# The first key unit of both cross attentions in seven half-size products, its weight sums by negated copies and adding copies

## The edit

The first key unit goes through `cross_columns` as "k0", in seven products in the order 1, 2, 5, 6, 7, 4, 3. Its weights are laid out by quarters in memory. The four weight sums are made by ScalarE, which copies quarters with the sign turned or kept, and by DMAs of GpSimd's queue that add one quarter to another in SBUF. They are issued during the attention heads of the mixer before. The four memory sums move ahead of the residual additions in the first layer, and behind the last four heads' pairs in the second. VectorE collects the blocks of k0 around `sum_pairs`. Some semaphores are merged.

```diff
+                if which == "k0":
+                    place["2"], begins, order = (1, 1), "126", "1256743"
+                for x in order:
...
+                    if which == "k0" and x in "5764":
+                        pe.wait_ge(key_weights_added, 128 * layer + 32 * ("5764".index(x) + 1))
...
             def cross(layer):
-                columns(f"xk{layer}_0_", raw, ready=lambda k: pe.wait_ge(mn_ready, 9 * layer + k + 1), banks=(5, 6))
+                cross_columns(layer, "k0", (5, 6, 7))
                 norm_of_sum(f"xa{layer}")
                 cross_columns(layer, "k", (4, 7, 5))
...
         @block.gpsimd
         def _(pool):
+            def add_key_weights(layer):
+
+                w11, w12, w21, w22 = key_quarters(layer)
+                for n, (dst, src, copied_) in enumerate(((kw[0], w12, 1), (w12, w22, 4), (kw[1], w12, 2), (kw[2], kw[1], 3))):
+                    pool.wait_ge(key_weights_copied, 4 * layer + copied_)
+                    if n:
+                        pool.wait_ge(key_weights_added, 128 * layer + 32 * n)
+                    for e in range(2):
+                        nc.gpsimd.dma_start(dst[half(e)].rearrange("p a b -> p (a b)"), src[half(e)].rearrange("p a b -> p (a b)"),
+                                            accum_op=ALU.add).then_inc(key_weights_added, 16)
...
+            def copy_key_weights(layer, first_, last_):
+
+                w11, w12, w21, w22 = key_quarters(layer)
+                u = plan[3][layer]
+                for n in range(first_, last_):
+                    if n == 0:
+                        act.wait_ge(loaded[slot_of[u]], 16 * nth[u])
+                    if n == 3:
+                        act.wait_ge(key_weights_added, 128 * layer + 32)
+                    dst, src, scale = ((kw[0], w11, -1.0), (kw[1], w11, 1.0), (kw[2], w21, -1.0), (w12, w12, -1.0))[n]
+                    fn(dst, src, ACT.Copy, scale=scale).then_inc(key_weights_copied, 1)
...
             def cross(layer, added):
                 if layer == 0:
                     root("mem")
+                first_block(layer, "k0")
                 pair_squares(added)
-                for j in range(2):
-                    copy(f"xk{layer}_0_{j}", kT[:, 2 * j:2 * j + 2, :], pairs)
...
+            def key_weights_behind(i):
+
+                if i == 4:
+                    act.wait_ge(rot_ready, 7)
+                    copy_key_weights(1, 0, 2)
+                if i == 5:
+                    copy_key_weights(1, 2, 4)
...
             for c in range(DC):
                 V.scalar_tensor_tensor(raw(c), memT[:, c, :], col("mem_norm0", c), rs[:, :], ALU.mult, ALU.mult).then_inc(mn_ready, 1)
+            for n in range(1, 5):
+                memory_sum(0, n)
             add("abo")
 
             def cross(layer):
                 dve.wait_ge(g16_ready, 1)
-                dve.wait_ge(mn_ready, 9 * layer + 8)
                 for x in (1, 2, 3):
-                    row_sum(layer, "k", x)
                     weight_sum(layer, "k", x)
+                block_22(layer, "k0")
                 sum_pairs(f"xa{layer}")
                 weight_sum(layer, "k", 4)
-                row_sum(layer, "k", 4)
+                block_21(layer, "k0")
+                block_11_of_first_keys(layer)
+                block_12(layer, "k0")
...
+            def block_11_of_first_keys(layer):
+
+                b = after_product(layer, "k0", "3")
+                c11 = block_of(layer, "k0")[0]
+                V.tensor_tensor(c11, c11, product_of(b, 1), ALU.add)
+                V.memset(spare[:, 0:1], 0.0).then_inc(freed[fillings[f"xk0{layer}_0"][0]], 1)
...
+            def behind_cd(i):
+
+                rotate_sliding(i)
+                if i >= 4:
+                    memory_sum(1, i - 3)
```

More of the change, by code:

```diff
@@ L119, in dense_units @@
     units = []
+    by_quarters = []
     def unit(w, r0, nr, c0, ncol):
@@ L138, in dense_units @@
             matrix(a["cd_w_out"])
+        by_quarters.append(len(units))
         matrix(a["xa_w_kv"][layer], 2 * D)
@@ L162, in dense_units @@
     matrix(a["w_o_2"])
-    return units, ada_units, gates_at
+    return units, ada_units, gates_at, by_quarters
 def program(nc, a, out, plan):
@@ L233, in program @@
         vw = [view(arena, 6144, 4, S), view(arena, 7168, 4, S), view(arena, 10240, 4, S)]
+        kw = [view(extra, 1024 * i, 4, S) for i in range(3)]
         mw = [view(arena, 10752, 4, S), view(arena, 11776, 4, S), view(lru_w_, 0, 4, S)]
@@ L402, in program @@
         dd_ready, dec_ready, er_ready = sem("decay_diff"), sem("decay_exp"), sem("decay_row_exp")
-        kg_ready, kd_ready, ekd_ready, ekx_ready = sem("decayed_kq"), sem("decayed_k_rows"), sem("tile_decay"), sem("tile_exp")
+        kg_ready, ekd_ready, ekx_ready = sem("decayed_kq_then_k_rows"), sem("tile_decay"), sem("tile_exp")
         dn_ready, dzt_ready = sem("delta_gated"), sem("dz_tanh")
@@ L416, in program @@
         tc_in, tt_in, t64_in = sem("small_inverses_loaded"), sem("diagonals_loaded"), sem("wide_inverses_loaded")
-        one_ready, zeroed, solved = sem("identity"), sem("diagonals_wide_and_states_zeroed"), sem("solved")
-        DIAGONALS_ZEROED, WIDE_ZEROED, STATES_ZEROED = 1, 2, 3
+        zeroed, solved = sem("identity_then_zeroed_matrices"), sem("solved")
+        IDENTITY, DIAGONALS_ZEROED, WIDE_ZEROED, STATES_ZEROED = 2, 3, 4, 5
+        key_weights_copied, key_weights_added = sem("key_weights_copied"), sem("key_weights_added")
         inv_ready = sem("head_roots_inverted")
@@ L459, in program @@
         MIXER = ("kc", "vc", "qd")
-        FIVE, THREE = ("k", "v0", "v1", "q0", "q1"), ("k", "q0", "q1")
+        SIX, FOUR = ("k0", "k", "v0", "v1", "q0", "q1"), ("k0", "k", "q0", "q1")
         SUMS_OF_UP = {1: ("s1", "s3", "s2", "s4")}
@@ L466, in weight_sums, with key_quarters @@
         def weight_sums(layer, which, n):
-            return 4 * (5 * layer + FIVE.index(which)) + n
+            return 4 * (5 * layer + SIX.index(which) - 1) + n
+        def key_quarters(layer):
+            t, at = slot_at(slot_of[plan[3][layer]])
+            return [view(t, at + 1024 * j, 4, S) for j in range(4)]
         def blocks_out_of(layer, which, n):
-            return 2 * (3 * layer + THREE.index(which)) + n
+            return 2 * (4 * layer + FOUR.index(which)) + n
         def block_of(layer, which):
-            rows_ = kT if which == "k" else qT
-            at_ = 4 * (which != "q0")
+            rows_ = kT if which[0] == "k" else qT
+            at_ = 4 * (which in ("k", "q1"))
             return [rows_[:, at_ + 2 * f:at_ + 2 * f + 2, TOK[t]] for t in range(TT) for f in range(2)]
@@ L1108, in cross_columns @@
                 cross_unit[layer, which] = u
-                m = [view(t, 0, 4, S) for t in (lru_w_, rtp)] if which == "k" else [hT[:, HALF[b_], :] for b_ in range(2)]
-                n = 3 * layer + THREE.index(which)
+                m = [view(t, 0, 4, S) for t in (lru_w_, rtp)] if which[0] == "k" else [hT[:, HALF[b_], :] for b_ in range(2)]
+                sums = kw if which == "k0" else vw
+                n = 4 * layer + FOUR.index(which)
                 ps = {}
                 place = {"1": (0, 0), "2": (0, 0), "4": (0, 1), "5": (1, 0), "3": (1, 0), "6": (2, 0), "7": (2, 1)}
-                lhs = {"1": w[:, HALF[0], FEAT[0]], "5": vw[0], "6": vw[1], "7": w[:, HALF[0], FEAT[1]], "4": vw[2],
-                       "2": w[:, HALF[1], FEAT[0]], "3": w[:, HALF[1], FEAT[1]]}
+                if which == "k0":
+                    w11, w12, w21, w22 = key_quarters(layer)
+                else:
+                    w11, w12, w21, w22 = (w[:, HALF[a_], FEAT[b_]] for a_ in range(2) for b_ in range(2))
+                lhs = {"1": w11, "5": sums[0], "6": sums[1], "7": w12, "4": sums[2], "2": w21, "3": w22}
                 rhs = {"1": m[0][:, :, TOK[0]], "5": vh[0], "6": vh[1], "7": vh[2], "4": m[1][:, :, TOK[1]],
                        "2": m[1][:, :, TOK[0]], "3": vh[3]}
-                for x in "1567423":
+                begins, order = "156", "1567423"
+                if which == "k0":
+                    place["2"], begins, order = (1, 1), "126", "1256743"
+                for x in order:
                     b, side_ = place[x]
                     name = f"x{which}{layer}_{b}"
-                    if x in "156":
+                    if x in begins:
                         ps[b] = fill(name, banks[b])
-                    if x in "5674":
+                    if which == "k0" and x in "5764":
+                        pe.wait_ge(key_weights_added, 128 * layer + 32 * ("5764".index(x) + 1))
+                    elif x in "5674":
                         pe.wait_ge(vw_ready, weight_sums(layer, which, "5674".index(x) + 1))
@@ L1133, in cross_columns @@
                                 pe.wait_ge(h_ready, (8, 32)[layer] + k + 1)
+                            if which == "k0" and x in "12" and f == 0:
+                                pe.wait_ge(mn_ready, 9 * layer + 4 * (x == "2") + k + 1)
```

(105 more changed lines are left out.)

## The program it belongs to

```python
def memory_cross_attention(h, mem, g_mem, w_q, w_kv, w_o):
    bsz, s, _ = h.shape
    mem_n = rmsnorm(mem, g_mem)
    q = (h @ w_q).reshape(bsz, s, XA_HEADS, XA_HEAD_DIM)
    k, v = jnp.split(mem_n @ w_kv, 2, axis=-1)
    ...
    sc = jnp.einsum("bqhd,bkhd->bhqk", q, k).astype(jnp.float32) * XA_HEAD_DIM ** -0.5
    p = jax.nn.softmax(sc, axis=-1)
    o = jnp.einsum("bhqk,bkhd->bqhd", p, v.astype(jnp.float32)).astype(h.dtype)
    return o.reshape(bsz, s, D_MODEL) @ w_o

for layer in range(DEPTH):
    ...  # h = h + mixer(rmsnorm(h))
    h = h + memory_cross_attention(rmsnorm(h, xa_norm[layer]), mem, xa_mem_norm[layer],
                                   xa_w_q[layer], xa_w_kv[layer], xa_w_o[layer])
    h = h + squared_relu_mlp(rmsnorm(h, mlp_norm[layer]), mlp_w_up[layer], mlp_w_down[layer])
```

## Where the time went without the edit

| what | before |
|---|---|
| time, median of 3 | 1568.77 us |
| profiled execution, its time and its span | 1568.56 us, 1565.9 us |
| TensorE matmul busy | 1391.7 us (89%) |
| TensorE weight loads busy | 1115.7 us (71%) |
| VectorE busy | 809.7 us (52%) |
| ScalarE busy | 310.9 us (20%) |
| GpSimd busy | 28.5 us (2%) |
| chain that ended last | PE 79%, DMA 18%, DVE 1%, ACT 1% |

### Its profile

How to read it: one execution, slowest core, us unless ns; L and a number is a source line. 1 busy time by engine, 2 the same in 40 slices (tenths; PEclk the granted TensorE clock), 3 DMA queues, 4 the chain that set the end, 5 groups by cost and what they waited for, 6 DMA issues and landing times.

```text
span 1565.9 us, 24152 instructions
## 1 busy us (share of the span) xinstructions
PE 1391.7 (89%) x10250; PEld 1115.7 (71%) x10250; DVE 809.7 (52%) x1634; ACT 310.9 (20%) x773; POOL 28.5 (2%) x51
## 2 busy tenths in 40 slices
PE   9999999999999999999999999999986545466567
PEld 8889999998888799999988888888743212123113
DVE  6847657879667666688797678834320000000000
ACT  1332022220024520222200344331201000001000
POOL 0000000000001000000000012000000000000000
PEclk9999999999999999999999999999999877787878
DMA  9624415776435154157665104356899999999998
GB/s 392 243 83 192 184 55 202 287 278 268 162 135 186 44 215 162 60 224 283 255 268 226 71 1 135 135 154 256 355 395 443 428 417 434 431 435 428 421 429 343
DMA packets 43690, 396.02 MB, mean 253 GB/s; under 512 B 16064, under 2 KB 19904, under 8 KB 22592
## 3 DMA queue, kind: packets, MB, share of 16 engines
q1 hardware_dynamic: 42112, 393.01, 62.4%
q10 hardware_dynamic: 1472, 1.49, 0.3%
HBM read 391.33 MB, written 2.63 MB: 252 GB/s over the span
## 4 chain that ended last, share of the span: by engine, by line
PE 79%; DMA 18%; DVE 1%; ACT 1%; issue 0%; ACTq 0%; DVEq 0%; SPq 0%
PE pb L573 34%; DMA ring<-in_w_experts 17%; PE pb L1264 12%; PE pb L1228 11%; PE pb L1135 5%; PE pb L673 4%; PE pb L735 3%; PE pb L1168 3%; PE pb L1313 2%; PE pb L1041 1%; PE pb L1339 1%; PE pb L1086 1%; PE pb L975 1%; PE pb L777 1%; PE pb L910 1%; DMA cols<-in_cols 0%
## 5 line engine op out<-in xcount | busy, mean ns | idle before, releaser
L573 PE MATMUL pb<-hT,ring 128*128 128x256 f32 x736 | 165.8, 382 | 0.0
L573 PE MATMUL pb<-ring,hT 128*32 128x512 f32 (+1 forms) x688 | 95.6, 666 | 77.8 <-DMA ring<-in_w_experts 76.6
L573 PEld LDWEIGHTS pb<-hT,ring 128*128 128x128 f32 x736 | 137.6, 190 | 23.4 <-issue 5.3
L3702 DVE SCALAR_TENSOR_TENSOR side<-side,pb 128x256 f32<-128x256 f32 x16 | 6.7, 422 | 249.9 <-ACT side L2014 249.9
L573 PEld LDWEIGHTS pb<-ring,hT 128*32 128x32 f32 (+1 forms) x688 | 27.5, 129 | 135.7 <-DMA ring<-in_w_experts 82.6
L2014 ACT ACTIVATE side<-pb 128x256 f32<-128x256 f32 (+2 forms) x58 | 23.2, 407 | 399.9 <-PE pb L573 383.2
L2014 ACT ACTIVATE arena<-pb 128x512 f32<-128x512 f32 (+6 forms) x121 | 52.5, 455 | 244.3 <-PE pb L573 82.1
L573 PE MATMUL pb<-ring,side 128*32 128x256 f32 (+1 forms) x640 | 41.7, 411 | 45.1 <-DMA ring<-in_w_experts 39.9
L3715 DVE TENSOR_TENSOR side<-pb,rstd 128x256 f32<-128x256 f32 x15 | 6.4, 425 | 119.0 <-PE pb L573 119.0
L573 PEld LDWEIGHTS pb<-ring,side 128*32 128x32 f32 x640 | 20.5, 122 | 63.6 <-DMA ring<-in_w_experts 43.1
L573 PE MATMUL pb<-arena 128*64 128x128 f32 (+4 forms) x464 | 61.1, 331 | 1.4 <-ACT arena L2014 0.9
(11 more groups left out here) (542 smaller groups left out, 2619.4 us busy)
## 6 DMA issues: line engine op xcount, KB each, us to landing
ring<-in_w_dense SPq DMA_DIRECT2D x85, 2048.0 KB, 7.6
ring<-in_w_experts SPq DMA_DIRECT2D x18, 2048.0 KB, 24.2
arena<-in_w_experts SPq DMA_DIRECT2D x6, 4096.0 KB, 40.7
ring<-in_w_experts SPq DMA_DIRECT2D x6, 4096.0 KB, 42.3
extra<-in_w_experts SPq DMA_DIRECT2D x9, 2048.0 KB, 46.2
arena<-in_w_experts SPq DMA_DIRECT2D x6, 2048.0 KB, 17.4
cons<-in_w_experts SPq DMA_DIRECT2D x9, 1024.0 KB, 44.5
arena<-in_w_experts SPq DMA_DIRECT2D x9, 1024.0 KB, 41.3
```

The lines of the kernel that those rows point to most:

```text
L573: return nc.tensor.matmul(o, l, r, start=st, stop=sp)
```

## Forecast, written ahead of the run

TensorE was taken to bound the kernel at the first key unit of both cross attentions, with VectorE deciding what reaches the end; +1.0 and -0.95 us cancel, giving 1568.9 us, range 1567.0 to 1571.5.

## Timing with the edit

Change in run time: +1.8%.

The changed kernel takes 1596.51 us, the median of four runs from 1594.67 to 1597.47, against 1568.94 us before in the same comparison: 27.6 us slower, a ratio of 1.0175 with a 95% interval of 1.0163 to 1.0187. The profiled span grew from 1565.9 to 1595.7 us.

The account below looks back on a forecast made before the run.

Parts of the forecast that it names:

- the chain of sums has time enough: Second cross attention: the chain of four adding copies has some 20 us; no row prices an adding copy.
- ScalarE's copies fit its idle time: In the attention heads: ScalarE's copies for the weight sums should fit its idle time there; no size given.
- The strongest way to the slower side: Adding copies at 10 us each hold up ScalarE's third copy, then product 4; about 1580 us; slower side's chance 0.14.
- Seven products: First key unit, both cross attentions: seven half-size products take 12.6 us instead of 13.8, 1.2 us less per unit.
- VectorE's order: First cross attention: memory sums, residual additions, weight sums, blocks, then squares on VectorE; the unit loses about 1 us.
- the third block: First cross attention: VectorE must sum it before the last product may start; forecast done at 137.5 us.
- the squares: First cross attention: VectorE's sum of squares, which the norm's matmul waits for, takes 2.5 us more, ending at 140.0.
- 0.95 was forecast: Second cross attention: blocks to 563.6, squares to 566.1, so the norm comes about 0.95 us earlier than 567.05.
- the net of about nothing: Both cross attentions together: 1.0 us lost in the first and 0.95 gained in the second cancel.

## Review

### Why the prediction was wrong

The prediction was 1568.9 us, within 1567.0 to 1571.5; the kernel took 1596.51 us. The main cause of the outcome is TensorE's wait for the chain of four adding copies (the weight sums, each issued as two halves) in both cross attentions: 20.1 us of waits, and behind them products at half clock that took 8.7 us longer than at full. With these adding copies left out, and TensorE waiting for ScalarE's copies alone, the kernel took 1568.62 us against 1568.66 us before.

- **The step that failed: that the chain of sums has time enough, and that ScalarE's copies fit its idle time.** The forecast gave the four sums of the second attention some 20 us and no price, since no row of before had one. One sum takes 9.8 us undisturbed, and with the weight loads that disturb the chain held back the four took 39.9 us; in the changed kernel, with one of the four slowed, they took 47.5 (542.11 to 589.66). TensorE waited 7.3 us in the first attention and 9.1 and 3.7 in the second; ScalarE's last copy waited 3.6 us for the first sum, and the key unit of the second attention began 1.9 us later.
- **Three things make up the price.** An adding copy of 256 KB between places of SBUF lands 4.5 us after its issue, one of 128 KB 3.2 us. The second half of a sum is issued only when the first has landed: with twice the room for descriptors five of the eight sums had both halves issued in a row and the kernel took 1582.61 us. And beside the weight loads four copies took 7.1 to 9.7 us to land: with those loads held back until the chain had ended, and nothing else changed, all took 4.4 to 4.6 and the kernel 1580.62 us. With both it took 1577.4 us.
- **What the Trainium skill would have given.** The Trainium skill, "DMA: Bandwidth & Descriptors", section "Anatomy of one DMA — SWDGE (gpsimd) path", fits a copy of GpSimd's queue by 2.0 us and its bytes at 436 GB/s. Worked out from that page of the Trainium skill, an estimate for 256 KB is 2.6 us. The fixed part agrees with the 1.9 us estimated here from the copies of 256 and 128 KB; the bytes do not: 128 KB more cost 1.3 us, which is about 100 GB/s for these adding copies of 64 partitions. No run has a copy of this size that does not add, or one of 128 partitions, so what makes the bytes slow stays open.
- **The strongest way to the slower side was the right one and too small.** It was told as adding copies of 10 us each that hold up a copy of ScalarE and then product 4, with a time of about 1580 us and a chance of 0.14. That is the price of an undisturbed sum, and with the weight loads held back the kernel took 1580.62 us, although this way had no term for the clock, so the nearness is in part luck. It named ScalarE's third copy; the one that waits for the first sum is the fourth. It left out what the loads do: in the first attention the fourth sum landed at 142.0, and at 134.2 with the loads held back, where TensorE did not wait for it. And it left out the clock. Behind each of the three waits TensorE's granted clock was 0.50, and a product took 3.6 us in place of 1.8: with the product after it, that makes the 8.7 us of both attentions. That level is the 1.2 GHz of the two that the Trainium skill names in "TensorE: Matmul & The Clock Gate", section "Part 1: The HAM clock gate (the "warmup" mystery)"; the rows at 0.50 agree.
- **The steps that held.** Seven products were forecast at 1.2 us less than the whole unit's 13.8; they take 12.5. VectorE's order eats this in the first attention: forecast were the third block at 137.5, the squares at 140.0 and a norm 1 us later, and without the adding copies product 3, which waits for that block, started at 137.69 and the norm at 140.21, 1.0 us later than before. The second attention gained 0.6 us where 0.95 was forecast. So the net of about nothing was right, and the time without adding copies was within 0.3 us of the forecast; it was not the time of the change.

### What to carry to other kernels

Work given to an idle engine's queue is free only if its whole chain, from issue to landing, with the waits inside, is shorter than the time until its first use; an unpriced step in a chain of four should set the range and not only a line on the slower side. Where the sums depend on each other, count the issues that wait for room and ask which bulk loads run at that time, since a small copy beside 2 MB loads here took about twice as long. A gap on TensorE can cost more than its length: here each of the three waits for a sum (3.7 to 9.1 us) was followed by a product at half the clock.

### What the hardware showed that was not expected

- Two adding copies of 64 rows did not stand in GpSimd's queue together with 256 of descriptor room (issued 4.7 to 4.9 us apart where undisturbed, of which the issuing instruction is 0.8), and in five of eight sums they did with 512 (1.6 to 1.8 us for both). The three that did not were the same in both kernels with 512. With half the bytes and as many rows and 256 of room they still did not.
- Beside weight loads of 2 MB an adding copy of 256 KB landed 7.1 to 9.7 us after its issue, alone 4.4 to 4.8. With the loads held back it was 4.5 again in the same place.
- TensorE's granted clock was 0.50 over the whole product (3.6 us) behind idle stretches of 7.3, 9.1 and 3.7 us, and 0.57 to 0.63 over the next product. With twice the room for descriptors, behind a wait of 10.1 us, it was 0.50 over the first product as well, but 1.00 over the next.
